# Latent weight tiles split ahead of the second rows; DVE scales the first half group; feed-forward ramp and bias rows reordered

## The chip, the cores and the metric

One Trainium2 chip, eight cores, one program on all of them. The metric is the device time in microseconds (us) of the slowest core. Each core has TensorE (PE, matmuls; PEld is its weight load), VectorE (DVE), ScalarE (ACT), GpSimd (POOL) and SyncE (SP, here only a DMA queue).

## What is computed

A decoder trunk of two layers on a sequence of 1024 rows of width 1024, conditioned by one vector. Layer 0 mixes with multi-head latent attention, layer 1 with sliding-window attention; each mixer is followed by a SwiGLU feed-forward of inner width 2816. The reference, cut to this:

```python
    cond = jax.nn.silu(c)
    for i in range(DEPTH):
        mod = (cond @ ada_w[i] + ada_b[i])[:, None, :]
        sh_m, sc_m, g_m, sh_f, sc_f, g_f = jnp.split(mod, 6, axis=-1)
        h = x * (1.0 + sc_m) + sh_m
        ...
        x = layer_norm(DEEPNORM_ALPHA * x + g_m * y, ln_mix_g[i], ln_mix_b[i])
        h = x * (1.0 + sc_f) + sh_f
        y = swiglu(h, ffn_w_gate[i], ffn_w_up[i], ffn_w_down[i])
        x = layer_norm(DEEPNORM_ALPHA * x + g_f * y, ln_ffn_g[i], ln_ffn_b[i])
```

In layer 0 the mixer first computes latents, `lat = h @ w_in`: 384 columns for queries, 256 + 64 for keys and values. In layer 1 it computes `qkv = h @ w_qkv + b_qkv` and ends with `o @ w_o + b_o`.

## The kernel before

Each core owns 128 rows of the output and, for layer 1, computes also the 128 rows before them; the latents of layer 0 are computed by each core for all 1024 rows, in four groups of 256 ("first" to "fourth rows" below). Nothing is exchanged between cores.

Every product is done in three matmuls (`three`, L395 to L397). A float32 operand is cut into a rounded part, written by ACT (`split`, L924; `w_rounded`), and a rest, written by DVE (`split`, L1265; `w_split`), and PE adds hi*hi, hi*lo and lo*hi. So each weight tile needs one ACT and one DVE instruction before PE may use it, and each tile of activations as well (L932 and L1311 for the rows `h`). Weight tiles have numbers in the order of use (`weight_tiles`); `LAND` gives the place where tile n lands by DMA and `SLOT` the place of its two parts. SP issues the load of a tile when DVE has split the one before it in the same place (`load_w`); ACT rounds a tile when PE has left its slot (`slot_done`).

The order of work on each engine is written out by hand, and an engine runs its list strictly in order. The parts that matter here:

**Latents.** DVE sums the adaLN shift and scale (`hmod`). Rows land in `xg`; POOL scales each group in eight instructions, one for each 128 channels (L1801, `h32_ok`), ACT rounds them in two halves (`round_h`), DVE writes the rests (`split_h`), each followed from the second rows on by one adaLN sum (`add_vec`, L1304). Between its scalings POOL issues the loads for these sums (`load_vec`, L1787), which wait for DVE (`vec_used`). PE computes the query latents of the first rows (two weight tiles), then the key/value latents of eight tiles of 128 rows (`kv_latent`, tiles 2 and 3). `lat_free` gives a bank back when DVE has copied it. Then come transposes of the normed latents (L456). SP loads the third rows once `h_split` is 2 and the fourth once it is 4, and then the query weights, tiles 4 to 6.

**Feed-forward.** For each unit u (block b = u // 2, rows t = u % 2 in layer 0) PE does `gate_up(u, 0)`, the transposes of unit u-1 (L680), `gate_up(u, 1)` and `down(u - 2)`. ACT and DVE do silu and the product `ff` (L1604), the rounding of the transposed product, the splits of coming tiles, and DVE also 48 adaLN sums for layer 1 (L1574) whose loads POOL issues (L1860). POOL meanwhile computes two residuals (`residual(t, 0)`, L1842 to L1845), loads LayerNorm rows, and then goes on with the adaLN loads. `xa_ok[1]`, set by the second residual, is waited for by DVE before the first tile of slot 3 (tile 19).

**Bias rows.** `bias` (L757) puts a bias row into a bank with a matmul of one row, as the start of an accumulation. `keep_clock` (L408) issues matmuls without use of their result.

Of the kernel before, what the change touches and what calls it, by code (L numbers as in the profile page):

```python
# [145 lines left out]
def build(nc, A):  # L146
    with ExitStack() as ctx:
# [135 lines left out]
        def banks(b, n=2):  # L283
# [13 lines left out]
        rows_in = [sem(f"rows_in{s}") for s in range(4)]  # L297
        (w_rounded, w_split, consts, const_r, cond_ok, ada0_used, fold0_mm, hmod_ok, ang_ok, trig_ok) = map(
            sem, "w_rounded w_split consts const_r cond_ok ada0_used fold0_mm hmod_ok ang_ok trig_ok".split())
        (h32_ok, h_round, h_split, qlat_mm, lat_mm, sq_ok, lat_free, rms_ok, q_norm, lat_norm, kr_ok, kr_round, kr_rest_ok) = map(  # L300
# [41 lines left out]
        def _(sp):  # L342
# [32 lines left out]
            for n in range(4, len(W)):  # L375
                if n == WT["w_gu", 0, 0, 0]:
                    sp.wait_ge(dense_mm, len(DENSE))
                    for t in range(2):
                        sp.dma_start(xa[t][:], A["xo"][t]).then_inc(xo_in, 16)
                load_w(n)  # L380
                if n == WT["w_qkv", 0]:
                    sp.wait_ge(ada1_used, 6 * KC)
                    sp.dma_start(b_row[:], A["b_qkv"]).then_inc(bias_in, 16)
                    sp.wait_ge(fold_mm, 2 * FI["D", 4] + 2)
                    sp.dma_start(bo_row[:], A["b_o"]).then_inc(bias_in, 16)
# [7 lines left out]
        def _(pe):  # L393
# [377 lines left out]
            for i in range(2):  # L771
                for k in range(2):
                    n = WT["w_qkv", 2 * i + k]
                    need_w(n)
                    pe.wait_ge(ht_split[0], 3 + k)
                    project(ps[:, 4 + i, :], 0, n, k).then_inc(sq_mm if k else sw_used, 1)
                    if (i, k) == (0, 0):
                        bias(ps[:, 5, :], b_row, BANK)
                    elif (i, k) != (1, 1):
                        bias(ps[:, i, :], b_row, WH * WD)  # L780
            keep_clock(8, 7)
            h_transposes(1, 1, 2)
            for t in range(2):
                for k in range(2):
                    n = WT["w_qkv", 4 + k]
                    need_w(n)
                    pe.wait_ge(ht_split[t], 3 + k)
                    mm = project(ps[:, t, :], t, n, k)
                    if k:
                        mm.then_inc(skv_mm, 1)  # L790
                    elif t:
                        mm.then_inc(sw_used, 1)
# [49 lines left out]
            for j in range(WKV):  # L842
# [12 lines left out]
                if j == 0:  # L855
                    window_scores(3)
                if j >= 2:
                    pe.wait_ge(so_split, j - 1)
                for a in range(2):
# [6 lines left out]

            pe.wait_ge(sexp_ok, WKV)
            for i in range(2):
                bias(ps[:, i, :], bo_row, i * BANK)
            pe.wait_ge(so_split, WKV)  # L870
# [16 lines left out]
        def _(act):  # L887
# [38 lines left out]
            def round_h(g):  # L926
                if g >= 2:
                    act.wait_ge(lat_mm, 2 * (g - 1))
                for i in range(2):
                    cs = slice(4 * i, 4 * i + 4)  # L930
                    act.wait_ge(h32_ok, KC * g + 4 * i + 4)
                    act.activation(h_hi[g % 2][:, cs, :], xg[:, g % 2, cs, :], ACT.Copy).then_inc(h_round, 1)  # L932
# [55 lines left out]
            split(1)  # L988
            round_h(1)
            split(2)  # L990
            split(3)
            q_squares(0)
            q_squares(1)
# [125 lines left out]
            def feed_forward(layer):  # L1119
# [10 lines left out]
                for u in range(nt * NF + 1):  # L1130
# [10 lines left out]
                    if layer and b + 1 < NF:  # L1141
                        split(WT["w_gu", 1, b + 1, 0])
                    act.wait_ge(gu_mm, u0 + u + 1)
                    if u >= 2:
                        act.wait_ge(gu_free, g0 + GN[layer]["U", u - 2] + 1)
                    act.activation(silu[:, u % 2, :], ps[:, 4 + n % 3, 0:FB], ACT.Silu).then_inc(silu_ok, 1)  # L1146
                    if layer == 0:
                        if u == 0:
                            round_ht(1, 0, 2)
                        split(WT["w_gu", 0, b + 1, t] if b + 1 < NF else WT["w_dn", 0, b] + t)  # L1150
                    else:
# [102 lines left out]
        def _(dve):  # L1254
# [25 lines left out]
            for u in range(2 * KC):  # L1280
# [13 lines left out]
                .then_inc(hmod_ok, 1)  # L1294

            def add_vec(s):

# [54 lines left out]
            split(1)  # L1352
            split_h(1)
            split(2)
            split(3)
            copy_q(0)
            copy_q(1)
# [203 lines left out]
            def feed_forward(layer):  # L1561
# [15 lines left out]
                for u in range(nt * NF + 1):  # L1577
# [21 lines left out]
                    if layer and b + 1 < NF:  # L1599
                        split(WT["w_gu", 1, b + 1, 0])  # L1600
                    dve.wait_ge(silu_ok, u0 + u + 1)
                    if u >= 2:
# [3 lines left out]
                    if layer == 0:  # L1606
                        if u == 0:
                            split_ht(1, 0, 2)
                        split(WT["w_gu", 0, b + 1, t] if b + 1 < NF else WT["w_dn", 0, b] + t)
                        done += ADA_FIRST[u]  # L1610
# [123 lines left out]
        def _(pool):  # L1734
# [63 lines left out]
            for g in range(4):  # L1798
                pool.wait_ge(x_in[g % 2], 16 * (g // 2 + 1))
                for c in range(KC):  # L1800
                    pool.tensor_scalar(xg[:, g % 2, c, :], xg[:, g % 2, c, :], hmod[:, 1, c:c + 1], hmod[:, 0, c:c + 1],  # L1801
# [81 lines left out]
            pool.wait_ge(h_ok[1], 2)  # L1883
            for t in range(2):
                residual(t, 0)
            for t in range(2):
# [97 lines left out]
```

## Time and profile before

| what | us |
|---|---|
| median of 3 runs | 711.96 |
| lowest, highest of them | 710.42, 713.84 |
| the profiled execution, whole | 705.59 |
| its span, first to last instruction, slowest core | 703.8 |
| spans of the eight cores | 700.6 to 703.8 |

The profile is of core 2, the slowest. Its times count from the first instruction of the span. "Busy" is the union of an engine's instructions; the idle time in a row is that of the engine just before the instruction, with what released it; a chain of waits follows the last instruction back from releaser to releaser. The matmuls' ends are modelled and overlap, so the distance between their starts tells more than one's length.

| core 2 | busy us | share of the span |
|---|---|---|
| PE | 614.0 | 87% |
| DVE | 539.4 | 77% |
| ACT | 315.1 | 45% |
| POOL | 190.6 | 27% |

### The profile page before, as it was taken

To read this page: it belongs to the slowest core of one execution; us is meant where nothing else is said; L and a number is where in the kernel's file an instruction comes from. 1 tells how busy PE (TensorE), PEld (TensorE's weight loads), DVE (VectorE), ACT (ScalarE), POOL (GpSimd) and SP (SyncE) were. 2 spreads that over 40 slices of the span, in tenths; PEclk is the share of its full clock that TensorE was granted. 3 is DMA by queue.
4 is the path that set the end of the run, shared out by engine and by line. 5 is a ranking of instruction groups with operands and counts; after the bars stand their busy time and mean duration, and the time that the engine had idled before them with its cause. 6 is when DMAs were issued, how large, how long until landed. Compare 5 with 4: busy or idle time off the path is not lost.

```text
span 703.8 us, 8028 instructions; the slowest of 8 cores (700.6 to 703.8 us)
## 1 busy us (share of the span) xinstructions
PE 614.0 (87%) x3018; PEld 512.4 (73%) x3018; DVE 539.4 (77%) x608; ACT 315.1 (45%) x430; POOL 190.6 (27%) x221
## 2 busy tenths in 40 slices
PE   0367898999999989888999999999999889999894
PEld 0366887789898877666778787787767657788683
DVE  4745867387676855786988888888798858889986
ACT  2124353454444433233343333343346746677671
POOL 7786620032121312647111114110000220007300
PEclk9998778778888999999999999999999999999998
DMA  8987347035152305946999998999453963899930
GB/s 241 344 297 254 100 142 238 1 97 173 67 174 71 109 31 139 321 139 199 303 329 333 336 331 295 314 341 325 173 177 125 317 225 121 271 334 341 340 147 30
DMA packets 29706, 152.15 MB, mean 216 GB/s; under 512 B 3890, under 2 KB 3938, under 8 KB 18660
## 3 DMA queue, kind: packets, MB, share of 16 engines
q1 hardware_dynamic: 16420, 105.40, 45.4%
q0 software_dynamic: 13248, 46.24, 20.6%
q8 instruction: 24, 0.39, 0.2%
q14 instruction: 14, 0.11, 0.1%
HBM read 151.10 MB, written 0.52 MB: 215 GB/s over the span
## 4 chain that ended last, share of the span: by engine, by line
PE 47%; DVE 27%; DMA 9%; ACT 6%; issue 6%; POOL 3%; SPq 1%; DVEq 0%; ACTq 0%
PE ps L395 15%; PE ps L397 14%; PE ps L396 14%; DVE w_lo L1265 7%; DVE acc L1304 4%; DMA xg<-in_xt 3%; DMA ln_b<-in_ln 2%; POOL xg L1801 2%; DVE row_max L1436 2%; DMA ada<-in_ada_w 2%; DMA ada_raw<-in_ada_w 2%; ACT w_hi L924 1%; DVE pt_lo L1449 1%; DVE k_lo L1431 1%; ACT prob L1052 1%
## 5 line engine op out<-in xcount | busy, mean ns | idle before, releaser
L1265 DVE TENSOR_TENSOR w_lo<-w_raw,w_hi 128x2048 fp32r<-128x2048 f32 (+2 forms) x89 | 208.9, 2354 | 37.2 <-ACT w_hi L924 36.8
L924 ACT ACTIVATE w_hi<-w_raw 128x2048 fp32r<-128x2048 f32 (+2 forms) x89 | 165.4, 1873 | 26.2 <-PE ps L397 24.9
L395 PE MATMUL ps<-w_hi,ht_hi 128*128 128x512 f32 x296 | 122.2, 413 | 10.2 <-DVE w_lo L1265 8.4
L397 PE MATMUL ps<-w_hi,ht_lo 128*128 128x512 f32 x296 | 116.4, 393 | 0.0
L396 PE MATMUL ps<-w_lo,ht_hi 128*128 128x512 f32 x296 | 116.3, 393 | 0.0
L395 PEld LDWEIGHTS ps<-w_hi,ht_hi 128*128 128x128 f32 x296 | 56.0, 189 | 27.6 <-DVE w_lo L1265 7.8
L397 PEld LDWEIGHTS ps<-w_hi,ht_lo 128*128 128x128 f32 x296 | 56.0, 189 | 12.3
L396 PEld LDWEIGHTS ps<-w_lo,ht_hi 128*128 128x128 f32 x296 | 56.1, 189 | 11.5 <-issue 1.2
L1860 POOL DMA_DIRECT2D ada_raw<-in_ada_w x48 | 25.9, 540 | 125.6 <-DVE acc L1574 79.1
L395 PE MATMUL ps<-w_hi,ft_hi 128*128 128x512 f32 x132 | 51.9, 393 | 1.4 <-DVE ft_lo L1582 1.0
L397 PE MATMUL ps<-w_hi,ft_lo 128*128 128x512 f32 x132 | 51.5, 390 | 0.0
L396 PE MATMUL ps<-w_lo,ft_hi 128*128 128x512 f32 x132 | 51.4, 389 | 0.0
L1127 ACT ACTIVATE ft_hi<-ps 128x256 fp32r<-128x256 f32 x33 | 12.6, 383 | 73.1 <-PE ps L680 73.1
L1819 POOL TENSOR_SCALAR prob<-prob,row_inv 128x1024 f32<-128x1024 f32 (+1 forms) x16 | 17.0, 1061 | 103.8 <-DVE row_inv L1443 103.8
L1574 DVE SCALAR_TENSOR_TENSOR acc<-ada_raw,cond,acc 128x1024 f32<-128x1024 f32 x32 | 40.9, 1278 | 2.0 <-DMA ada_raw<-in_ada_w 1.2
L1304 DVE SCALAR_TENSOR_TENSOR acc<-ada_raw,cond,acc 128x1024 f32<-128x1024 f32 x32 | 42.0, 1312 | 0.1
L1146 ACT ACTIVATE silu<-ps 128x256 f32<-128x256 f32 x33 | 12.7, 384 | 62.5 <-PE ps L397 62.5
L1052 ACT ACTIVATE prob<-ps,neg_max 128x1024 f32<-128x1024 f32 (+1 forms) x16 | 17.0, 1062 | 51.7 <-DVE neg_max L1437 51.7
L395 PE MATMUL ps<-w_hi,h_hi 128*128 128x320 f32 (+1 forms) x80 | 28.7, 359 | 12.0 <-DVE h_lo L1311 6.8
L1787 POOL DMA_DIRECT2D ada_raw<-in_ada_w x32 | 18.4, 574 | 53.7 <-DVE acc L1304 48.4
L416 PE MATMUL ps<-ones,acc 128*128 128x1 f32 x32 | 7.1, 352 | 29.3 <-DVE acc L1287 29.3
L1801 POOL TENSOR_SCALAR xg<-xg,hmod 128x256 f32<-128x256 f32 x32 | 31.1, 981 | 0.9 <-DMA xg<-in_xt 0.6
(277 smaller groups left out, 1397.1 us busy)
## 6 DMA issues: line engine op xcount, KB each, us to landing
w_raw<-in_w_gu SPq DMA_DIRECT2D x44, 1024.0 KB, 10.2
ada_raw<-in_ada_w POOLq DMA_DIRECT2D x80, 512.0 KB, 7.7
w_raw<-in_w_dn SPq DMA_DIRECT2D x22, 1024.0 KB, 10.0
ada<-in_ada_w SPq DMA_DIRECT2D x16, 512.0 KB, 10.9
w_raw<-in_w_o SPq DMA_DIRECT2D x8, 1024.0 KB, 7.5
w_raw<-in_w_qkv SPq DMA_DIRECT2D x6, 1024.0 KB, 6.9
xg<-in_xt SPq DMA_DIRECT2D x4, 1024.0 KB, 10.3
w_raw<-in_w_qb SPq DMA_DIRECT2D x3, 768.0 KB, 8.2
```

The costliest lines, as they stand in the source:

```text
L395: pe.matmul(out, stat[0], mov[0], start=first, stop=False, skip_group_check=True)
L396: pe.matmul(out, stat[0], mov[1], start=False, stop=False, skip_group_check=True)
L397: return pe.matmul(out, stat[1], mov[0], start=False, stop=last, skip_group_check=True)
L924: act.activation(w_hi[SLOT[n]][:, 0:width], land[LAND[n]][:, 0:width], ACT.Copy).then_inc(w_rounded, 1)
L1052: act.activation(prob[:, t, t * P:SEQ], banks(2 * t)[:, t * P:SEQ], ACT.Exp, bias=neg_max[:, col:col + 1], scale=MLA_SCALE, accum_out=row_ ...
L1265: dve.tensor_tensor(w_lo[SLOT[n]][:, 0:width], land[LAND[n]][:, 0:width], w_hi[SLOT[n]][:, 0:width].bitcast(F32), ALU.subtract).then_inc(w ...
L1304: dve.scalar_tensor_tensor(acc[q][:], ada_raw[:, s % 2, :], cond[:, kc:kc + 1], acc[q][:], ALU.mult, ALU.add).then_inc(vec_used, 1)
L1574: dve.scalar_tensor_tensor(late_acc[v], late_raw[slot], cond[:, kc:kc + 1], late_acc[v], ALU.mult, ALU.add).then_inc(ada1_used, 1)
L1787: pool.dma_start(ada_raw[:, s % 2, :], A["ada_w"][layer, which, s % KC]).then_inc(ada_in[s % 2], 16)
L1801: pool.tensor_scalar(xg[:, g % 2, c, :], xg[:, g % 2, c, :], hmod[:, 1, c:c + 1], hmod[:, 0, c:c + 1], ALU.mult, ALU.add).then_inc(h32_ok, 1)
L1819: pool.tensor_scalar(prob[:, t, t * P:SEQ], prob[:, t, t * P:SEQ], row_inv[:, col:col + 1], 1.0, ALU.mult, ALU.mult).then_inc(p_ok[t], 1)
L1860: pool.dma_start(late_raw[k % 4], A["ada_w"][layer, which, k % KC]).then_inc((ada1_in + ada_in)[k % 4], 16)
```

## The change

It has five parts.

1. **First half of the first rows on DVE.** DVE scales channels 0 to 3 of the first rows (`scale_h`, semaphore `first_rows`) before its first weight split; POOL scales channels 4 to 7 only. ACT waits for `first_rows` before its first rounding.
2. **Latent weights first.** ACT and DVE do the splits of tiles 2 and 3 before the rounding and the rests of the second rows.
3. **SP waits** for the fourth rows to land (`x_in[1]` at 32) before it loads tile 4.
4. **Feed-forward ramp of layer 0.** At u = 1, tile `w_gu 0,1,1` is split ahead of silu (ACT) and of `ff` (DVE). POOL's second residual waits until DVE has split tile `w_dn 0,0`.
5. **Bias rows of layer 1.** The `b_qkv` row of bank 1 moves behind the transposes of the second tile of rows; the two `b_o` rows move into the window loop, at j = 2 and 3.

```diff
@@ SP
+                if n == 4:
+                    sp.wait_ge(x_in[1], 32)
                 load_w(n)
@@ PE, layer 1
                     if (i, k) == (0, 0):
                         bias(ps[:, 5, :], b_row, BANK)
-                    elif (i, k) != (1, 1):
-                        bias(ps[:, i, :], b_row, WH * WD)
+                    elif (i, k) == (0, 1):
+                        bias(ps[:, 0, :], b_row, WH * WD)
             keep_clock(8, 7)
             h_transposes(1, 1, 2)
+            bias(ps[:, 1, :], b_row, WH * WD)
@@
                 if j >= 2:
+                    pe.wait_ge(sexp_ok, 3)
+                    bias(ps[:, j - 2, :], bo_row, (j - 2) * BANK)
                     pe.wait_ge(so_split, j - 1)
@@
-            pe.wait_ge(sexp_ok, WKV)
-            for i in range(2):
-                bias(ps[:, i, :], bo_row, i * BANK)
             pe.wait_ge(so_split, WKV)
@@ ACT, round_h
-                    act.wait_ge(h32_ok, KC * g + 4 * i + 4)
+                    if g or i:
+                        act.wait_ge(h32_ok, KC * g + 4 * i)
+                    else:
+                        act.wait_ge(first_rows, 4)
@@ ACT, and alike on DVE with split_h
             split(1)
-            round_h(1)
             split(2)
             split(3)
+            round_h(1)
@@ ACT, and alike on DVE ahead of silu_ok
+                    if layer == 0 and u == 1:
+                        split(WT["w_gu", 0, 1, 1])
                     act.wait_ge(gu_mm, u0 + u + 1)
@@
-                        split(WT["w_gu", 0, b + 1, t] if b + 1 < NF else WT["w_dn", 0, b] + t)
+                        if u != 1:
+                            split(WT["w_gu", 0, b + 1, t] if b + 1 < NF else WT["w_dn", 0, b] + t)
@@ DVE
+            def scale_h(g, c):
+                return dve.tensor_scalar(xg[:, g % 2, c, :], xg[:, g % 2, c, :], hmod[:, 1, c:c + 1], hmod[:, 0, c:c + 1],
+                                         ALU.mult, ALU.add)
+
+            dve.wait_ge(hmod_ok, 2)
+            dve.wait_ge(x_in[0], 16)
+            for c in range(4):
+                scale_h(0, c).then_inc(first_rows, 1)
@@ POOL
-                for c in range(KC):
+                for c in range(0 if g else 4, KC):
@@
-            for t in range(2):
-                residual(t, 0)
+            residual(0, 0)
+            pool.wait_ge(w_split, WT["w_dn", 0, 0] + 1)
+            residual(1, 0)
```

How the instructions stand. DVE in the latents, before (a row is a line, an operation, out<-in with shapes, and the semaphores waited for; `h_lo_85` are the first rows, `h_lo_86` the second):

```order
L1293 SCALAR_TENSOR_TENSOR hmod<-ps,ada_b 128x8
L1265 TENSOR_TENSOR w_lo<-w_raw,w_hi 128x1536 [waits w_rounded]
L1311 TENSOR_TENSOR h_lo_85<-xg,h_hi_83 128x1024 [waits h_round] x2
L1265 TENSOR_TENSOR w_lo<-w_raw,w_hi 128x1536 [waits w_rounded]
L1311 TENSOR_TENSOR h_lo_86<-xg,h_hi_84 128x1024 [waits h_round]
L1304 SCALAR_TENSOR_TENSOR acc_53<-ada_raw,cond,acc_53 128x1024 [waits ada_in0,ab_in]
L1311 TENSOR_TENSOR h_lo_86<-xg,h_hi_84 128x1024 [waits h_round]
L1304 SCALAR_TENSOR_TENSOR acc_53<-ada_raw,cond,acc_53 128x1024 [waits vec_used,ada_in1]
L1265 TENSOR_TENSOR w_lo<-w_raw,w_hi 128x1280 [waits w_rounded] x2
```

The same place in the change (its line numbers run 8 to 20 higher):

```order
L1301 SCALAR_TENSOR_TENSOR hmod<-ps,ada_b 128x8
L1305 TENSOR_SCALAR xg<-xg,hmod 128x256 [waits x_in0,hmod_ok]
L1305 TENSOR_SCALAR xg<-xg,hmod 128x256 x3
L1273 TENSOR_TENSOR w_lo<-w_raw,w_hi 128x1536 [waits w_rounded]
L1328 TENSOR_TENSOR h_lo_85<-xg,h_hi_83 128x1024 [waits h_round] x2
L1273 TENSOR_TENSOR w_lo<-w_raw,w_hi 128x1536 [waits w_rounded]
L1273 TENSOR_TENSOR w_lo<-w_raw,w_hi 128x1280 [waits w_rounded] x2
L1328 TENSOR_TENSOR h_lo_86<-xg,h_hi_84 128x1024 [waits h_round]
L1321 SCALAR_TENSOR_TENSOR acc_53<-ada_raw,cond,acc_53 128x1024 [waits ada_in0,ab_in]
L1328 TENSOR_TENSOR h_lo_86<-xg,h_hi_84 128x1024 [waits h_round]
L1321 SCALAR_TENSOR_TENSOR acc_53<-ada_raw,cond,acc_53 128x1024 [waits vec_used,ada_in1]
```

Four scalings stand ahead of the first split, and the two splits of 128x1280 (tiles 2 and 3) now stand ahead of the rests of the second rows and of the two adaLN sums between them. ACT's list moves in the same way.

DVE in the ramp, before, from the rests of the second tile of rows at u = 0 (the split right behind them is tile 15; `ft_lo` belongs to the unit before; the two splits of the row with x2 further down are tiles 16 and 17):

```order
L1557 TENSOR_TENSOR ht_lo<-ps,ht_hi 128x4x128 [waits ht_round1] x2
L1265 TENSOR_TENSOR w_lo<-w_raw,w_hi 128x2048 [waits w_rounded]
L1582 TENSOR_TENSOR ft_lo<-ps,ft_hi 128x256 [waits ft_round]
L1604 TENSOR_TENSOR ff<-silu,ps 128x256 [waits silu_ok]
L1265 TENSOR_TENSOR w_lo<-w_raw,w_hi 128x2048 [waits w_rounded] x2
L1582 TENSOR_TENSOR ft_lo<-ps,ft_hi 128x256 [waits ft_round]
L1574 SCALAR_TENSOR_TENSOR ada_acc<-ada_raw,cond,ada_acc 128x1024 [waits ada1_in0,ab1_in]
```

The same place in the change:

```order
L1574 TENSOR_TENSOR ht_lo<-ps,ht_hi 128x4x128 [waits ht_round1] x2
L1273 TENSOR_TENSOR w_lo<-w_raw,w_hi 128x2048 [waits w_rounded]
L1599 TENSOR_TENSOR ft_lo<-ps,ft_hi 128x256 [waits ft_round]
L1273 TENSOR_TENSOR w_lo<-w_raw,w_hi 128x2048 [waits w_rounded]
L1623 TENSOR_TENSOR ff<-silu,ps 128x256 [waits silu_ok]
L1273 TENSOR_TENSOR w_lo<-w_raw,w_hi 128x2048 [waits w_rounded]
L1599 TENSOR_TENSOR ft_lo<-ps,ft_hi 128x256 [waits ft_round]
L1591 SCALAR_TENSOR_TENSOR ada_acc<-ada_raw,cond,ada_acc 128x1024 [waits ada1_in0,ab1_in]
```

One of the two splits, tile 16, now stands ahead of the product `ff` of u = 1; tile 17 stays behind it.

POOL from the second residual of layer 0 on, in the change (`neg_mean` opens it; before, its first row waits for `h_ok1` alone):

```order
L1862 TENSOR_SCALAR neg_mean<-mean_var,rstd 128x1 [waits h_ok1,w_split]
L1863 TENSOR_SCALAR xa_106<-res_108,rstd,neg_mean 128x1024 [waits pool_own]
L1864 TENSOR_TENSOR xa_106<-xa_106,ln_g_101 128x1024 [waits pool_own]
L1865 TENSOR_TENSOR xa_106<-xa_106,ln_b_103 128x1024 [waits pool_own]
L1847 DMA ln_g_101<-in_ln 128x1024 [waits xa_ok1,xa_ok0]
L1847 DMA ln_b_103<-in_ln 128x1024
L1880 DMA ada_raw<-in_ada_w 128x1024 [waits ada1_used] x28
```

Nothing is reordered here, but the LayerNorm rows and 28 adaLN loads stand behind the new wait.

## Rows read from the trace of the kernel before

**Rows 1.** page: span, and busy us (share) xinstructions of each engine

```profile
span 703.8 us, 8028 instructions; the slowest of 8 cores (700.6 to 703.8 us)
...
PE 614.0 (87%) x3018; PEld 512.4 (73%) x3018; DVE 539.4 (77%) x608; ACT 315.1 (45%) x430; POOL 190.6 (27%) x221
```

**Rows 2.** timeline, PE, latents: start, us, engine line op out<-in xcount [idle <-releaser]

```profile
43.20 0.69 PE L395 MATMUL ps<-w_hi,h_hi 128*128 128x384 f32 x1 [6.80 <-DVE h_lo L1311]
...
59.72 0.61 PE L395 MATMUL ps<-w_hi,h_hi 128*128 128x320 f32 x1 [5.17 <-DVE w_lo L1265]
```

**Rows 3.** chain of waits, 0 to 140 us: start us, us, what

```profile
22.99 22.82 DMA xg<-in_xt
45.91 3.65 POOL xg L1801 x4
...
50.16 4.18 POOL xg L1801 x4
...
73.27 3.35 POOL xg L1801 x4
...
77.21 4.74 POOL xg L1801 x4
...
86.82 1.94 PE ps L456 x8
```

**Rows 4.** timeline, PE, ramp of layer 0's feed-forward

```profile
313.58 0.38 PE L680 MATMUL ps<-ident,ff 128*128 128x128 f32 x2
...
322.09 0.65 PE L395 MATMUL ps<-w_hi,ht_hi 128*128 128x512 f32 x1 [2.44 <-DVE w_lo L1265]
...
326.53 0.44 PE L395 MATMUL ps<-w_hi,ft_hi 128*128 128x512 f32 x1
```

**Rows 5.** timeline, PE, around the bias rows of layer 1

```profile
531.22 0.50 PE L395 MATMUL ps<-w_hi,ht_hi 128*128 128x512 f32 x1 [0.92 <-DVE w_lo L1265]
...
572.67 1.98 PE L757 MATMUL ps<-bo_row,ones 1*128 1x512 f32 x4
```

**Rows 6.** timeline, DVE, latents

```profile
20.86 0.98 DVE L1284 TENSOR_SCALAR acc<-ada,cond 128x1024 f32<-128x1024 f32 x1 [0.35 <-DMA ada<-in_ada_w]
...
36.66 1.75 DVE L1265 TENSOR_TENSOR w_lo<-w_raw,w_hi 128x1536 fp32r<-128x1536 f32 x1
...
58.09 2.88 DVE L1265 TENSOR_TENSOR w_lo<-w_raw,w_hi 128x1280 fp32r<-128x1280 f32 x2
```

**Rows 7.** tile xg: duration ns min/median/max, first and last start us

```profile
L1801 POOL TENSOR_SCALAR xg<-xg,hmod x32: 544/556/4148, 37.4 to 80.2; 128x256 f32<-128x256 f32 x32
...
L1311 DVE TENSOR_TENSOR h_lo<-xg,h_hi x8: 1212/1225/1568, 41.6 to 83.1; 128x1024 fp32r<-128x1024 f32 x8
```

**Rows 8.** timeline, POOL, latents

```profile
72.63 0.59 POOL L1787 DMA_DIRECT2D ada_raw<-in_ada_w  x1 [8.11 <-DVE acc L1304]
```

**Rows 9.** DMA that POOL issued at 61.7 us: KB, us to landing

```profile
ada_raw<-in_ada_w POOLq DMA_DIRECT2D x1, 512.0 KB, 9.4
```

**Rows 10.** timeline, DVE, ramp

```profile
318.97 7.44 DVE L1265 TENSOR_TENSOR w_lo<-w_raw,w_hi 128x2048 fp32r<-128x2048 f32 x2 [1.39 <-ACT w_hi L924]
```

**Rows 11.** chain of waits, 308 to 330 us

```profile
314.19 0.23 PE ps L396
```

**Rows 12.** stretches: busy us of PE, PEld, DVE, ACT, POOL; PEclk, DMA share, GB/s

```profile
320.00:330.00 10.00, 7.91 (x27) 6.27 (x28) 10.00 (x5) 1.39 (x3) 9.36 (x4) 0.83 0.58 200
360.00:370.00 10.00, 9.59 (x40) 6.88 (x39) 8.83 (x8) 2.93 (x4) 1.18 (x3) 1.00 0.99 347
```

**Rows 13.** timeline, POOL, residuals of layer 0

```profile
311.54 2.40 POOL L1844 TENSOR_TENSOR xa<-xa,ln_g 128x1024 f32<-128x1024 f32 x1
...
324.34 4.33 POOL L1845 TENSOR_TENSOR xa<-xa,ln_b 128x1024 f32<-128x1024 f32 x1
```

**Rows 14.** timeline, DVE, an adaLN sum in the full stretch

```profile
360.71 1.28 DVE L1574 SCALAR_TENSOR_TENSOR ada_acc<-ada_raw,cond,ada_acc 128x1024 f32<-128x1024 f32 x1 [0.71 <-DMA ada_raw<-in_ada_w]
```

**Rows 15.** timeline, DVE, the last o_lo of the window attention

```profile
573.59 0.85 DVE L1701 TENSOR_TENSOR o_lo<-ps,o_hi 64x256 fp32r<-64x256 f32 x2 [1.20 <-ACT o_hi L1223]
```

More of the change, by code:

```diff
@@ L297, in build @@
         rows_in = [sem(f"rows_in{s}") for s in range(4)]
-        (w_rounded, w_split, consts, const_r, cond_ok, ada0_used, fold0_mm, hmod_ok, ang_ok, trig_ok) = map(
-            sem, "w_rounded w_split consts const_r cond_ok ada0_used fold0_mm hmod_ok ang_ok trig_ok".split())
+        (w_rounded, w_split, first_rows, consts, const_r, cond_ok, ada0_used, fold0_mm, hmod_ok, ang_ok, trig_ok) = map(
+            sem, "w_rounded w_split first_rows consts const_r cond_ok ada0_used fold0_mm hmod_ok ang_ok trig_ok".split())
         (h32_ok, h_round, h_split, qlat_mm, lat_mm, sq_ok, lat_free, rms_ok, q_norm, lat_norm, kr_ok, kr_round, kr_rest_ok) = map(
@@ L1352, in _ @@
             split(1)
-            split_h(1)
             split(2)
             split(3)
+            split_h(1)
             copy_q(0)
@@ L1600, in feed_forward @@
                         split(WT["w_gu", 1, b + 1, 0])
+                    if layer == 0 and u == 1:
+                        split(WT["w_gu", 0, 1, 1])
                     dve.wait_ge(silu_ok, u0 + u + 1)
@@ L1608, in feed_forward @@
                             split_ht(1, 0, 2)
-                        split(WT["w_gu", 0, b + 1, t] if b + 1 < NF else WT["w_dn", 0, b] + t)
+                        if u != 1:
+                            split(WT["w_gu", 0, b + 1, t] if b + 1 < NF else WT["w_dn", 0, b] + t)
                         done += ADA_FIRST[u]
```

## The prediction

> **What bounds the kernel now.** I read the page first: TensorE (PE) is busy 87% of a 703.8 us span, VectorE (DVE) 77% [rows 1]. A change of order can only win where PE is idle or at the low clock, so I went to PE's rows that have an idle time, and then to the chain of waits. The edits touch four stages. The latent stage (span time 36 to 90) has the large holes: PE waits 6.80 us until 43.20 for h_lo, and 5.17 us before 59.72 for a weight split [rows 2]. Between those and the latent transposes at 86.82 the chain runs through GpSimd (POOL), which scales each group of rows in eight instructions of 128x256 [rows 3]. The reader should see that PE does not end this stage. The feed-forward ramp of layer 0 has one hole, 2.44 us before 322.09, again for a weight split [rows 4]. The bias rows of layer 1 stand where PE waits anyway [rows 5].
>
> **The first rows.** DVE gains four scalings of 128x256 ahead of the first weight split. One of four times the width took 0.98 us [rows 6]; with three more fixed parts I estimate 1.3 us for the four. From 36.7, where DVE now begins that split [rows 6], the sum is 1.3 + 1.75 for the split + 1.22 for h_lo [rows 6, 7] = 41.0, and PE starts at 41.2 for 43.20 [rows 2]: 2.0 us. ScalarE's rounding hides beside the split. POOL's remaining four scalings take 0.556 us each when nothing holds them, but one took 4.148 [rows 7], across three DVE instructions in a row. DVE is now without a gap until 41.1, so I place them from 41.2 to 43.1, against 43.6 before; the second half of the first rows is ready 0.5 us sooner, before PE needs it.
>
> **The weight splits ahead of the second rows.** The two splits of the key/value latent weights took 2.88 us together, from 58.09 [rows 6], behind work on the second rows. Moved ahead, the first stands at 47.5 to 49.0 and the second, whose slot PE must leave first, at about 49.9 to 51.3. PE finishes the query latents 11.3 us after their start as before, at 52.5, and finds both done: the 5.17 us hole goes. Two of the key/value latents then run to 59.5. Read by PE alone the third would start 8.8 us sooner.
>
> **What takes part of it back.** The same move puts DVE's splits over POOL's scaling of the second rows, which starts when they land at 45.91 [rows 3] and cannot start sooner. Its halves took 3.65 and 4.18 us [rows 3]. I let the first scaling wait until 49.0 and a later one until 51.3: first half ready at 52.2 (49.5 before), second at 57.0 (54.3). h_lo, an adaLN sum and the copies then end at 62.3, so the third latent starts 5.9 us sooner, not 8.8. The third rows are scaled by 66.8, and the adaLN load that waited 8.11 us for DVE until 72.63 [rows 8] goes out at 66.8, 5.8 sooner. The fourth rows took 3.35 and 4.74 us with a load between [rows 3]; with one more scaling held I get 76.6 for 81.95, and the transposes at 81.4 for 86.82 [rows 3]: **5.4 us**.
> If POOL instead got in between any two DVE instructions, the first scaling of the second rows would run at 47.5, not 49.0, and later ones about one instruction sooner; the stage would gain 6.5 us. I forecast without it, as the 4.148 us scaling was passed over twice.
> The Trainium skill (SBUF — State Buffer, section "SBUF: two separate sides") says that DVE and GpSimd share one port pair, that whichever starts first has it for its whole instruction, and that the other fully blocks. Taking turns in that way is the first half of rival (1).
>
> **The added queue wait.** SP holds the query weights, and all weight loads behind them, until the fourth rows have landed, at about 65 in my schedule. Their first split comes some 20 us after that: nothing. In exchange the adaLN load that took 9.4 us [rows 9] beside them should take 4 to 5. At 9.4 it would end after DVE is ready for it, so this edit protects about 2 us and adds none.
>
> **The ramp.** At step u=1 the split of the second gate/up tile moves ahead of silu and of the product ff. Its slot is free at 313.5, where PE turns to the transposes [rows 4]. ScalarE rounds it by 316.3; DVE splits it from 316.4, after ft_lo. Beside POOL's residual it takes some 3.1 instead of 2.3 us (a pair of splits there took 7.44 [rows 10]), so it ends at 319.6 and ff at 320.0, which holds PE's transposes 0.6 us. PE starts the second half of gate/up(2) at 320.4 for 322.09 [rows 4]. Without the hole I expect 0.23 us a matmul [rows 11]: twelve are done at 323.2, where the next began at 326.53 [rows 4]; 1.6 us of that is clock (0.83 granted over these 10 us [rows 12]). The down tile's split is done by 322.2, as POOL's second residual is held until then. Gain at that point: 3.3 us.
> That residual ended at 328.67, its last tensor_tensor taking 4.33 us where an undisturbed one took 2.40 [rows 13]. Held until 322.2, with DVE half idle behind it, it ends at 329 to 330. So the LayerNorm rows and the next adaLN load, queued behind it on POOL, go out no sooner than before, while DVE wants that load 3.3 us sooner. From 340 to 490 the DMA engines are full (0.99 of the time, 347 GB/s [rows 12]) and DVE already waits for adaLN tiles as they land [rows 14]. Bounds: all 3.3 us kept, or 2.8 given back. PE itself waited little in this stretch, so part should show; nearest to the one 0.71 us wait of [rows 14] I take **2.6 us**.
>
> **The bias rows.** One of b_qkv moves into the gap before 531.22, where PE waits 0.92 us [rows 5] for a split at the end of a chain on DVE: nothing. The two of b_o take PE 1.98 us from 572.67 [rows 5], and the last o_lo, which PE needs anyway, ends at 574.44 [rows 15]: at most 0.2 us. Put one each into two earlier waits for DVE they are covered there; if that cover were gone, each would cost 1.0 us. PE now idles before the output projection, so its clock may fall or rise at another point: 1.5 us either way, taken as 0.
>
> **Sum.** 5.4 + 2.6 + 0 = 8.0 us. What follows each stage keeps its waits, and later loads are tied to splits, so the gains shift the rest whole. The profiled execution took 705.59 us (span 703.8) and would take 697.6. It stands 6.4 us under the median of the runs shown, 711.96; I take the difference off that: **704.0 us**.
>
> **Rivals.**
> (1) POOL is held less. Taking turns, the latent stage gives 6.5; not held at all, PE sets it and it gives 8.5. With 3.3 from the ramp this is 9.8 to 11.8 us; at its far end 700.2. For: most scalings ran at 0.556. Against: the 4.148.
> (2) The DMA engines take the ramp back: 5.4 + 0.5, 706.1. For: rows 12 and 14. Against: weight tiles are issued sooner too, into a slice where DMA was busy 0.58 of the time [rows 12].
> (3) POOL's fourth rows end the latent stage with only PE's earlier start won, and the ramp is taken back: 2 + 0.5, 709.5, within 0.5%.
> (4) Slower: POOL starved at the start. DVE is nearly unbroken from 36.7 to 51.3. Each scaling held like the 4.148 one costs 3.6 us on the chain; it needs over three beyond my schedule (8.0, and the 3.6 of 0.5%, make 11.6) to end slower, and four give 718. Against: such a hold needs three DVE instructions without a gap, and the new order has two such places.
> That the edits do not do what they say is excluded by the order of instructions.
>
> **The numbers.** Forecast 0.48 (701 to 707 by itself), (1) 0.20, (2) 0.13, (3) 0.13, (4) 0.06. A difference below 0.5% (3.6 us) cannot be told from none by a measurement of this kernel. Faster by more: 0.78, all but a little of the first three; within: 0.16; slower: 0.06. The range of 8 in 10 takes (1), (2) and part of (3): 699 to 709.
>
> **What would show it.** PE's first latent matmul at 41.2; no wait before the key/value latents; second rows scaled at about 57; transposes near 81.4. In the ramp: the second half of gate/up(2) without a wait over 1 us, and of 3.3 us gained there 2.6 left at the end of layer 0's feed-forward. Wrong: second rows scaled by 55 (rival 1), PE waiting over 2 us between 345 and 490 (rival 2), transposes later than 84 (rivals 3 and 4).

## The result and the profile after

The changed kernel took **703.48 us** (median of 4 runs, 702.57 to 705.79), the kernel before 711.19 us (4 runs, 709.70 to 713.84): ratio 0.9892, 95% interval 0.9853 to 0.9932. Taken again later, beside the last experiments, the ratio was 0.9954 (0.9927 to 0.9980). Both intervals lie below 1, so both say faster, by about 1% and 0.5%. Together they say some 0.65% (each weighted by its interval), 4.6 us, so the first value alone probably flatters the change. Runs in which a die was slowed down at a lower clock are left out of every comparison, here and below.

| | before | after |
|---|---|---|
| profiled execution, us | 705.59 | 703.74 |
| its span, slowest core | 703.8 (core 2) | 702.0 (core 0) |
| spans of the eight cores | 700.6 to 703.8 | 689.4 to 702.0 |
| modulation vector to first PE matmul | 6.5 | 4.9 |
| modulation vector to latent transposes, median of cores | 51.2 | 45.4 |
| transposes of the second tile of rows to first down matmul, layer 0 | 18.1 to 21.5 | 15.1 to 15.6 |

The three last lines are differences of times within each core of the profiled execution; "modulation vector" is the moment when DVE has written `hmod`. First the spans of the cores, after:

```profile
core 0: 702.0 us, clock 0.975
core 1: 690.8 us, clock 0.977
core 2: 690.4 us, clock 0.973
core 3: 701.1 us, clock 0.977
core 4: 700.6 us, clock 0.974
core 5: 692.3 us, clock 0.977
core 6: 689.4 us, clock 0.980
core 7: 697.6 us, clock 0.980
```

Against the same cores of before, four are 8 to 13 us shorter (1, 2, 5 and 6), and the others between 4 us shorter and 1.4 us longer; the metric is the slowest. Much of this distance is older than the ramp: at the transposes of the second tile of rows, the ramp's start, the cores already stand 10.0 us apart (297.1 us in core 6, 307.1 in core 4), against 5.4 in the kernel before (303.6 to 309.0). At the end it is 12.6. Which stage between the latent transposes (81.6 to 84.8) and the ramp pulls them apart stays open.

PE of core 0 in the latents, after: only rows with an idle time (in brackets) stand here. The middle row is the third key/value latent.

```profile
42.78 0.69 PE L397 MATMUL ps<-w_hi,h_hi 128*128 128x384 f32 x1 [5.27 <-DVE h_lo L1328]
...
62.76 0.41 PE L397 MATMUL ps<-w_hi,h_hi 128*128 128x320 f32 x1 [2.91 <-issue]
83.03 1.55 PE L458 MATMUL ps<-ident,lat 128*128 128x128 f32 x8 [3.77 <-DVE qt_lo L1389]
```

The 5.17 us wait before the key/value latents [rows 2] is gone; 2.91 us of waiting stand before the third ones, and the transposes come at 83.03 for 86.82 [rows 3], though this core got its modulation vector 1.1 us later. The chain of waits of the same stretch:

```profile
24.30 22.30 DMA xg<-in_xt
46.59 0.10 issue
46.69 5.75 POOL xg L1821 x4
...
53.04 4.21 POOL xg L1821 x4
...
57.85 4.19 POOL xg L1821 x4
...
62.62 4.92 POOL xg L1821 x4
...
68.14 4.20 POOL xg L1821 x4
72.34 8.06 DMA ada_raw<-in_ada_w
80.40 0.03 issue
80.42 1.28 DVE acc L1321
81.71 1.19 DVE qt_lo L1389 x3
```

Read it downwards: from 46.69 to 72.34 POOL scales without a break, 26 us for 20 scalings and the loads between them, and the load that it sends at 72.34 lands at 80.40. DVE came free of its rests at 80.46, so load and DVE end the stage together. An earlier start of PE would not move this chain. DVE's work does: the 20 scalings took 23.3 us, and at the 0.55 us of the undisturbed ones they would take 11; the rest is POOL held beside DVE. An instruction of scaling took 0.54 to 3.22 us:

```profile
L1821 POOL TENSOR_SCALAR xg<-xg,hmod x28: 544/687/3217, 38.5 to 77.1; 128x256 f32<-128x256 f32 x28
```

The ramp, after: PE, then DVE, then POOL, each from its timeline.

```profile
317.53 0.44 PE L682 MATMUL ps<-ident,ff 128*128 128x128 f32 x2 [1.44 <-DVE ff L1623]
317.72 0.48 PE L397 MATMUL ps<-w_hi,ht_hi 128*128 128x512 f32 x1
...
320.56 0.39 PE L397 MATMUL ps<-w_hi,ft_hi 128*128 128x512 f32 x1
```

```profile
309.54 3.18 DVE L1273 TENSOR_TENSOR w_lo<-w_raw,w_hi 128x2048 fp32r<-128x2048 f32 x1 [1.11 <-ACT w_hi L926]
312.64 0.41 DVE L1599 TENSOR_TENSOR ft_lo<-ps,ft_hi 128x256 fp32r<-128x256 f32 x1
312.98 4.16 DVE L1273 TENSOR_TENSOR w_lo<-w_raw,w_hi 128x2048 fp32r<-128x2048 f32 x1
317.06 0.41 DVE L1623 TENSOR_TENSOR ff<-silu,ps 128x256 f32<-128x256 f32 x1
317.39 2.28 DVE L1273 TENSOR_TENSOR w_lo<-w_raw,w_hi 128x2048 fp32r<-128x2048 f32 x1
```

```profile
308.16 2.41 POOL L1864 TENSOR_TENSOR xa<-xa,ln_g 128x1024 f32<-128x1024 f32 x1
310.65 4.34 POOL L1865 TENSOR_TENSOR xa<-xa,ln_b 128x1024 f32<-128x1024 f32 x1
319.77 0.26 POOL L1862 TENSOR_SCALAR neg_mean<-mean_var,rstd 128x1 f32<-128x1 f32 x1 [4.78 <-DVE w_lo L1273]
...
327.79 0.62 POOL L1847 DMA_DIRECT2D ln_g<-in_ln  x1 [0.56 <-POOL xa L1865]
...
334.92 0.54 POOL L1880 DMA_DIRECT2D ada_raw<-in_ada_w  x1 [0.99 <-DVE ada_acc L1591]
```

The hole before gate/up(2) [rows 4] is gone: twelve matmuls run from 317.72 to 320.56 without a wait. The new ramp also takes nearly the same in every core, while the old one took 20.6 to 21.5 us in the three cores that came to it first (0, 5 and 6) and 18.1 to 18.2 in the other five: in that execution the old ramp drew the cores together, from 5.4 us apart to 2.3, and the new one leaves the 10.0 us as they are. But POOL sends the LayerNorm rows 7.2 us behind the first down matmul now; in before its residual ended 2.1 us behind it (328.67 [rows 13], 326.53 [rows 4]), with the same 0.56 us to the load 2.7. What that costs is seen in the waits of DVE and PE between 325 and 372 us: core 0, which comes late, then core 1, which comes early.

```profile
DVE ada_acc L1591 <- DMA ada_raw<-in_ada_w: 6.3, 4, 2.6
...
PE ps L397 <- DVE w_lo L1273: 3.9, 3, 2.3
```

```profile
DVE ada_acc L1591 <- DMA ada_raw<-in_ada_w: 2.5, 3, 1.1
```

Core 1 has no such row of PE. The four adaLN loads that follow the LayerNorm rows (sent from 328.9 us on in core 0, from 324.2 in core 1) took this long, least, median and most, in core 0 and in core 1:

```profile
DMA to landing us min/median/max: 10.8/12.4/15.4
```

```profile
DMA to landing us min/median/max: 7.3/7.5/8.5
```

Core 0 reached its first down matmul at 320.6, core 1 at 315.8; cores 3, 4 and 7 at 317.7 to 322.7, cores 2, 5 and 6 at 312.7 to 315.9. The cores that come early to the stretch of full DMA engines get their tiles sooner, and those that come late wait: PE of 0, 3, 4 and 7 loses 2.3 to 4.4 us between 340 and 363 us, that of the other four at most 0.2. Being late is not the whole of it, as core 4 came last and lost least.

From 325 to 335 us cores 1, 2, 5 and 6 moved 360, 377, 327 and 381 GB/s, while 0, 3, 4 and 7 moved 100, 143, 116 and 224; from 335 to 345 all eight moved 309 to 345. The late four are one of each pair of neighbours (0 and 1, 2 and 3, 4 and 5, 6 and 7). This is no accident of one run. In 10 of the 13 compared runs of the changed kernel, and in 40 of 50 when the variants below that keep the new order of the splits in both stages are counted in, the four slowest cores are one of each such pair. By chance it would be 23%; no other way to pair the cores reaches more than 26 of the 50, and the kernel before shows it in 19 of 77. Within a pair the two spans differ by 9.7 us in the changed kernel and by 3.1 before (medians).

### The profile page after: what moved, and what is told of

It reads as the page before. It is cut to its first block, busy times and chain, and to the rows that moved or that the text cites. A ratio compares the mean times of both kernels' runs of the same rounds, so it can differ in the third digit from the quotient of the medians.

```text
span 702.0 us, 8031 instructions; the slowest of 8 cores (689.4 to 702.0 us)
## 1 busy us (share of the span) xinstructions
PE 600.8 (86%) x3018; PEld 498.1 (71%) x3018; DVE 538.3 (77%) x612; ACT 314.6 (45%) x430; POOL 191.5 (27%) x217
## 4 chain that ended last, share of the span: by engine, by line
PE 48%; DVE 23%; DMA 12%; issue 5%; ACT 5%; POOL 5%; SPq 1%; DVEq 0%; ACTq 0%; POOLq 0%
PE ps L397 15%; PE ps L399 14%; PE ps L398 14%; DVE w_lo L1273 7%; DMA ada_raw<-in_ada_w 4%; POOL xg L1821 3%; DMA xg<-in_xt 3%; DVE acc L1321 3%; DMA ln_b<-in_ln 3%; DMA ada<-in_ada_w 2%; DVE row_max L1453 1%; PE ps L631 1%; DVE ht L1568 1%; DVE ht L1566 1%; ACT w_hi L926 1%
## 5 line engine op out<-in xcount | busy, mean ns | idle before, releaser
L1880 POOL DMA_DIRECT2D ada_raw<-in_ada_w x48 | 25.9, 540 | 125.4 <-DVE acc L1591 79.4
L397 PE MATMUL ps<-w_hi,h_hi 128*128 128x320 f32 (+1 forms) x80 | 27.0, 338 | 8.2 <-DVE h_lo L1328 5.3
L1821 POOL TENSOR_SCALAR xg<-xg,hmod 128x256 f32<-128x256 f32 x28 | 33.0, 1184 | 1.8 <-DMA xg<-in_xt 1.5
L397 PEld LDWEIGHTS ps<-w_hi,ft_hi 128*128 128x128 f32 x132 | 24.8, 188 | 10.8 <-DVE w_lo L1273 4.2
```

Source lines behind the costliest of these rows:

```text
L397: pe.matmul(out, stat[0], mov[0], start=first, stop=False, skip_group_check=True)
L1880: pool.dma_start(late_raw[k % 4], A["ada_w"][layer, which, k % KC]).then_inc((ada1_in + ada_in)[k % 4], 16)
```

## The experiments

Ratios are to the kernel before on the same chip, with 95% intervals. "Transposes" is the start of the latent transposes after the modulation vector, median of the eight cores. "Spread" is the span of the slowest core less that of the fastest, median of the compared runs; "mean core" the mean of the eight spans, likewise. All of these are worked out from the starts in the traces and the spans listed with the runs. The first four rows were measured on one chip, the next four on a second and the last four on a third, so ratios of different groups compare less well than those within one.

| kernel | ratio | transposes | mean core | spread |
|---|---|---|---|---|
| before again | 1.0002 (0.9966 to 1.0037) | 51.2 | 703.6 | 8.9 |
| latent part | 0.9919 (0.9885 to 0.9953) | 44.6 | 697.7 | 8.9 |
| ramp | 1.0014 (0.9984 to 1.0043) | 51.1 | 702.1 | 13.4 |
| bias rows | 1.0012 (0.9964 to 1.0060) | 51.2 | 704.6 | 9.5 |
| rows later | 0.9940 (0.9900 to 0.9980) | 45.4 | 699.1 | 13.4 |
| no hold | 0.9927 (0.9901 to 0.9953) | 45.7 | 696.7 | 15.8 |
| no queue wait | 0.9908 (0.9873 to 0.9944) | 47.5 | 697.7 | 13.2 |
| ScalarE scales | 0.9919 (0.9889 to 0.9949) | 44.8 | 696.8 | 16.1 |
| after again | 0.9954 (0.9927 to 0.9980) | 44.9 | 697.5 | 15.7 |
| order only | none, two runs to compare | 45.9 | 698.3 | 15.5 |
| scaling only | 0.9998 (0.9967 to 1.0029) | 50.5 | 702.5 | 12.1 |
| ScalarE scales, no ramp | 0.9912 (0.9875 to 0.9948) | 44.3 | 696.6 | 9.8 |

### Before again

No edit.

> The kernel before, unchanged, to see how far its eight cores stand apart from run to run. In the profile of before the cores end within 3.2 us of each other (700.6 to 703.8); in that of after they fall into two groups (689.4 to 692.3, and 697.6 to 702.0). Theory A (the change pulls the cores apart, and those that come late lose time in the stretch with full DMA engines): before keeps its cores within 4 us in every run and its ratio is 1.000 within 0.003. Theory B (the groups are there in both kernels, and the profiled run of before was a lucky one): spreads of 8 to 12 us show in runs of before as well.

Neither theory as it was worded. Theory A wanted before within 4 us in every run, and no run was (4.1 to 13.4): the spread was 8.9 us, and 6.9 over the other runs of the kernel before in the same comparison, so the 3.2 us of the profiled execution was a narrow one, as theory B has it. But the first four runs of the changed kernel stand at 11.3 to 14.2, so the medians do differ, as theory A has it; single runs of the two kernels overlap. Ratios of single kernels carry 0.3 to 0.4% of doubt here.

### The latent part alone

The parts 1, 2 and 3 of the change on the kernel before.

> Latent stage alone: VectorE scales half of the first rows, two weight splits go ahead of the second rows, the query weights wait for the fourth rows; ramp and bias rows as before. My sum: 5.4 us of the whole, ratio 0.992, transposes of the latents 5.4 us sooner after the modulation vector than before. Rival (what is won early is lost where the DMA engines are full): transposes as early, but the slowest core gains only 1 to 3 us, ratio 0.996 to 0.998, with waits of PE over 2 us in all between 340 and 370 us.

0.9919: 5.8 us of 711, my 5.4 within 0.4 us, with an interval of 2.4 us either way. The mean core gained 5.8 us too (703.5 for before in this comparison). No core had a wait of PE over 0.25 us between 341 and 500: the rival is out.

### The ramp alone

Part 4 on the kernel before.

> Feed-forward ramp of layer 0 alone: the split of the second gate/up tile one step sooner, POOL's second residual held for the down tile's split. My sum: 3.3 us sooner at the first down tile, 2.6 us in the end, ratio 0.996. Rival 2 (the DMA engines take it back): 3.3 us at the down tile, 0.5 us in the end, ratio 0.999, with waits of PE for weight splits between 340 and 370 us.

Nothing that can be told in the slowest core (the interval ends at a gain of 1.1 us, so the 2.6 us are out), 1.4 us in the mean core, and the spread doubled from 6.9 to 13.4 us. At the down tile the gain is there (15.0 to 15.7 us from the transposes in all cores). Between 340 and 370 the PE of five cores (those with the first down matmul after 323) then waited 1.5 to 3.8 us for splits, and those waited for adaLN tiles; the other three waited at most 0.8. This is rival 2's mechanism, at its full price.

### The bias rows alone

Part 5 on the kernel before.

> The bias rows of layer 1 alone. My sum: 0, ratio 1.000 within 0.002 (1.5 us either way for the clock). If the 1.98 us of the two b_o rows were on the path, it would be 1 to 2 us faster, ratio 0.997 to 0.998; if the cover in the two earlier waits were missing, 1 to 2 us slower.

No difference that can be told. Neither of the two prices of 1 to 2 us shows.

### LayerNorm rows sent later

```diff
-            load_rows(2)
             for k in range(4, 4 * KC):
+                if k == 20:
+                    load_rows(2)
                 load_late(k)
```

> The changed kernel, with the two loads of LayerNorm rows (1 MB) that POOL issues ahead of the fifth adaLN load of layer 1 moved behind the twentieth (their first reader stands at 453 us). Theory C (the full DMA engines take the ramp's gain back, in the cores that come late): 1 MB less in the stretch from 328 to 345 us, about 3 us at 347 GB/s; the waits of PE between 340 and 370 us, 3 to 5 us in four cores of the changed kernel, fall to 0 to 2, and the slowest core ends 1 to 3 us sooner, about 701 to 702. Rival (those waits come from where the loads stand on POOL, behind the held residual, and not from bandwidth): the fifth load goes out only 1.2 us sooner, the waits stay at 2 to 4 us, and the time stays at 703 to 704.

The waits of PE between 340 and 370 fell to 0 to 1.5 us in every core, which is theory C's sign and not the rival's: the two loads caused them. But the gain did not come: the loads only moved the wait to where they now stand, in all eight cores (2.6 to 4.1 us each, at 403 to 418, where PE of the changed kernel waits in none). Core 0, waits of PE and of DVE between 395 and 425:

```profile
PE ps L397 <- DVE w_lo L1273: 1.8, 1, 1.8
PE ps L682 <- DVE ff L1623: 1.2, 1, 1.2
```

```profile
DVE acc L1591 <- DMA ada_raw<-in_ada_w: 7.3, 4, 3.2
```

In this stretch a megabyte has no free place. That before, the hole which the ramp edit closed gave it the time, is the likely reading; no run shows it.

### Without the hold of POOL's second residual

```diff
             residual(0, 0)
-            pool.wait_ge(w_split, WT["w_dn", 0, 0] + 1)
             residual(1, 0)
```

> The changed kernel without the hold of POOL's second residual: it starts as soon as the first has ended. My working: the down tile's split runs beside it and takes up to 2 us longer, the loads behind it go out 0 to 1 us sooner; 0 either way, 703 to 705. If the hold is what makes the adaLN loads late (waits of 3 to 5 us of PE between 340 and 370): these go, and it is 2 us faster, 701 to 702. If the hold protects the ramp as the change means it: first down matmul 1 to 2 us later in every core, 704 to 706.

First down matmul 15.6 us after the transposes in all eight cores, as with the hold; loads sent 0.8 us sooner; five cores still wait 2.7 to 4.7 us. The hold neither protects the ramp nor makes the waits.

### Without SP's wait

```diff
-                if n == 4:
-                    sp.wait_ge(x_in[1], 32)
```

> The changed kernel without SP's wait for the fourth rows. My prediction: this wait protects about 2 us, since the adaLN load beside the query weights then takes 9.4 us and ends after VectorE is ready for it: latent transposes 2 us later, 705 to 706. Rival: that load is hidden anyway, and the fourth rows (66.3 us landed) were no later for it: no change, 703 to 704.

The stage is 2.1 us longer (47.5 for 45.4), as the prediction had it, and the first exponential of attention is as much later (97.3 us after the modulation vector for 95.2, median of the cores). DVE waits 2.0 to 3.7 us for an adaLN load in every core; core 2:

```profile
70.42 1.28 DVE L1319 SCALAR_TENSOR_TENSOR acc<-ada_raw,cond,acc 128x1024 f32<-128x1024 f32 x1 [1.98 <-DMA ada_raw<-in_ada_w]
```

At the end of the program the 2 us cannot be told: 0.9908 lies between the two values of the changed kernel, which were taken in other comparisons.

### Order only, scaling only

Order only drops part 1 of the change, scaling only drops part 2 (both keep the ramp and SP's wait).

> The changed kernel with the first rows scaled by POOL alone, as before; the splits stay ahead of the second rows. My sum has POOL's scaling of the later rows set the end of the latent stage, so PE's earlier start is worth nothing at its end: PE starts 6.5 us after the modulation vector instead of 4.9, transposes within 1 us of the changed kernel's 45.4 us after that vector, ratio as the changed kernel's within 0.002. Rival (PE's start carries through): transposes 1.6 us later, 1.6 us slower.

> The changed kernel with the splits of the key/value latent weights behind the second rows, as before; VectorE still scales half of the first rows. PE starts 4.9 us after the modulation vector, but waits 6 to 8 us before the key/value latents, as their weights are split after the second rows: transposes 50 to 51 us after that vector as in the kernel before, 5 us slower than the changed kernel, ratio 0.997 to 1.000. Rival (the scaling on VectorE is what frees POOL and gives the stage its gain): transposes at 46 to 48, ratio 0.993 or under.

PE of core 2, idle times only, first order only, then scaling only:

```profile
43.56 0.69 PE L397 MATMUL ps<-w_hi,h_hi 128*128 128x384 f32 x1 [6.80 <-DVE h_lo L1316]
...
82.96 1.52 PE L458 MATMUL ps<-ident,lat 128*128 128x128 f32 x8 [3.82 <-DVE qt_lo L1377]
```

```profile
43.20 0.69 PE L397 MATMUL ps<-w_hi,h_hi 128*128 128x384 f32 x1 [5.89 <-DVE h_lo L1328]
...
59.91 0.60 PE L397 MATMUL ps<-w_hi,h_hi 128*128 128x320 f32 x1 [6.27 <-DVE w_lo L1273]
88.05 1.87 PE L458 MATMUL ps<-ident,lat 128*128 128x128 f32 x8 [4.17 <-DVE qt_lo L1389]
```

The order of the splits, beside SP's wait, which both keep, gives 5.3 of the stage's 5.8 us (51.2 to 45.9), the scaling on DVE 0.5 with it and 0.7 without. With the scaling alone PE starts sooner and only waits longer in front of the key/value latents. Of order only the time itself stays open, with two runs; its traces carry the verdict.

### ScalarE takes half of POOL's scaling

```diff
             def round_h(g):
+                if g:
+                    act.wait_ge(x_in[g % 2], 16 * (g // 2 + 1))
+                    for c in range(4):
+                        act.activation(xg[:, g % 2, c, :], xg[:, g % 2, c, :], ACT.Identity, bias=hmod[:, 0, c:c + 1],
+                                       scale=hmod[:, 1, c:c + 1]).then_inc(first_rows, 1)
@@ POOL
-                for c in range(0 if g else 4, KC):
+                for c in range(4, KC):
```

> The changed kernel, with ScalarE scaling four of the eight chunks of the second, third and fourth rows ahead of its rounding, and POOL the other four. Theory (POOL's scaling, passed over beside VectorE's splits, sets the latent stage): the 2.9 us wait of PE for the third latents goes, transposes 3 to 5 us sooner after the modulation vector (45.2 now, 40 to 42 then), 700 us in the end or a little under. Rival: the fourth rows' landing (66 us) and the queue behind ScalarE's added work (4 x 0.4 us a group) set the stage next: transposes 0 to 2 us sooner, 702 to 704.

The wait before the third latents went in every core, but the median of the transposes came only 0.6 us sooner (44.8 for 45.4), as the rival had it: 42.0 to 43.1 us in cores 2, 4 and 6, 44.8 to 46.2 in the other five. It is not the landing of the fourth rows, which the rival named, that parts them: in cores 0 and 2 ScalarE began to scale these rows at 68.64 and 68.45, after they had landed (66.2 and 63.7). What parts them is an adaLN load, for which DVE waits before it can write the last rests. First core 0, then core 2:

```profile
78.64 1.28 DVE L1326 SCALAR_TENSOR_TENSOR acc<-ada_raw,cond,acc 128x1024 f32<-128x1024 f32 x1 [4.24 <-DMA ada_raw<-in_ada_w]
```

```profile
75.18 1.28 DVE L1326 SCALAR_TENSOR_TENSOR acc<-ada_raw,cond,acc 128x1024 f32<-128x1024 f32 x1 [0.96 <-DMA ada_raw<-in_ada_w]
```

Both loads were sent at the same time (67.24 and 67.05); they took 11.4 and 8.1 us. After 72 us DVE waits for such loads 3.65 to 4.35 us in cores 0, 1, 3, 5 and 7, and 0 to 1.6 in 2, 4 and 6. So with POOL relieved the adaLN load ends the stage. The instruction took 0.59 us, not the 0.4 of the expectation.

```profile
L932 ACT ACTIVATE xg<-xg,hmod x12: 585/588/590, 50.7 to 69.9; 128x256 f32<-128x256 f32 x12
```

### The changed kernel again, and ScalarE's scaling without the ramp

> The changed kernel once more, beside the three below and the kernel before on one chip. Its first ratio was 0.9892 (0.9853 to 0.9932), that of the latent part alone 0.9919 (0.9885 to 0.9953), that of the ramp alone 1.0014. If the parts add up as the parts alone say, it comes to 0.992 within 0.003; if the ramp keeps the 2.6 us of my sum, to 0.989 or under.

> A try for a better kernel: ScalarE scales four chunks of each later group of rows, the latent part and the bias rows as in the changed kernel, the ramp as in the kernel before. With ScalarE's scaling the transposes of the latents came 42.0 to 46.2 us after the modulation vector (44.1 to 47.4 in the changed kernel). If the ramp's edit brings nothing in the end, this is as fast as the changed kernel or 1 to 2 us faster, with no waits of PE over 2 us in all between 340 and 500; if the ramp keeps 2.6 us, it is 1 to 2 us slower than with it.

The changed kernel's 0.9954 is on the side of "the parts add up as alone" (0.992), not on that of a ramp that keeps 2.6 us. Without the ramp edit the try reached 0.9912 on the same chip, with a spread of 9.8 us for 15.7. Between 340 and 500 no core's PE waited over 0.7 us for splits; core 4 waited 1.4 us once for `ff`, as cores of the kernel before do. It is ahead of the changed kernel by 0.4%, less than the two intervals together can vouch for; the latent part alone (0.9919) does as well as far as these runs can tell.

## Why the prediction was right, and where it was not

**The time.** 703.48 us stands beside 704.0 in the first comparison. It is right there partly by luck: the second comparison puts the change at 3.3 us, and the part that was to give the other 2.6 us gives none that can be told.

**First rows.** The start of PE was won by 1.5 us (4.9 us after the modulation vector for 6.5, rounded), not 2.0: DVE's four scalings took 2.03 us beside POOL's own, not my 1.3.

**Splits ahead, and what POOL takes back.** Right, with 1.1 us of later modulation vector in core 0: second rows scaled at 57.3 (57.0 foreseen), third at 67.5 (66.8), fourth at 77.6 (76.6), transposes at 83.03 (81.4). The stage gave 5.8 to 6.3 us by the cores' medians, and 5.8 us of time in the kernel with this part alone; 5.4 were forecast. Order only and scaling only show that it is the place of the splits, and not PE's earlier start, that shortens the stage. That POOL's chain sets the end is read from the chain of waits; relieving POOL won 0.6 us by the median, so the adaLN load stands close behind it.

**POOL against DVE.** The forecast without turns between back-to-back DVE instructions held: the longest scaling took 3.22 us, from 39.8 on, over DVE's split at 39.85 and its rests at 41.51, and one took 2.83 us over the pair of splits at 46.01. In the ramp POOL did get its turn. There `ft_lo`, which reads PSUM (`ps`), stands between the two splits, and the rows agree to 0.2 us with exclusive turns: DVE's split of 309.54, 2.28 us by itself, ends at 312.72, and POOL's end at 310.57 plus 2.28 is 312.85; POOL's add of 310.65 ends at 314.99, and 312.72 plus its undisturbed 2.40 [rows 13] is 315.12; DVE's next split ends at 317.14, and 314.99 plus 2.28 is 317.27. By the Trainium skill (SBUF — State Buffer, section "SBUF: two separate sides") whichever of the two starts first holds the shared port pair for its whole instruction and the other blocks; the rows of this stretch agree. The 3.22 us scaling adds that POOL can be passed over between two DVE instructions in a row. The ramp's sum had priced the split of tile 16 beside POOL at 3.1 us; with a whole turn of POOL in front of it, it took 4.16.

**The queue wait.** Right for the stage, of which it protects 2.1 us; in the time nothing can be told. The load it was to help, sent at 61.99 in core 0, took 5.7 us, where 4 to 5 were foreseen and 9.4 measured before. But the next two, sent at 67.50 and 72.34, now stand beside the query weights and took 10.5 and 8.1 us, where the two sent at 72.63 and 76.58 before took 3.5 and 3.6. The prediction had no term for them, and the second is the load at the end of the chain of waits above.

**The ramp: the step that failed.** The step from "PE itself waited little in this stretch" to 2.6 of 3.3 us kept was wrong. At the down tile 2.6 us were won at least (18.1 to 15.6; 3.3 foreseen). Of these, 1.6 us came from the twelve matmuls at the higher clock, as foreseen, and 1.0 from their earlier start, where 1.7 were foreseen: the split of tile 16 took 4.16 us, so that PE waited 1.44 us for ff and not 0.6. But in the end nothing that can be told stayed in the slowest core. Two LayerNorm rows and four adaLN loads were now asked for within 7.1 us (core 0, 327.79 to 334.92), where they had been asked for over 11.7 (core 2 of before, 329.23 to 340.95), and the four loads took 10.8 to 15.4 us each for 7.3 to 10.1; the late cores gave it all back at 340 to 363 us. That was rival (2) for this one term, with its sign of PE waiting over 2 us there, and by the run of the ramp alone (1.0014) it left nothing, where I had left it 0.5 us. Whether fewer adaLN sums in the first steps of the feed-forward would keep the gain was not tried. The wait of DVE in [rows 14] was read as small; it could have been read as a sign that this queue had no slack.

**Not foreseen at all:** that the cores do not gain alike. The ramp won 2.6 us or more in each core at its down tile and nothing in the slowest at the end. Mostly one core of each pair of neighbours is early and the other late. The early ones moved 327 to 381 GB/s while their neighbours were still in the ramp and asked for little, and all moved 309 to 345 once both asked. That speaks for neighbours taking bandwidth from each other, the early one having its tiles before the other asks. No run kept one core of a pair idle, so this is argued and not shown.

**The bias rows.** Nothing, as forecast.

## What to carry to other kernels

Take the chain of waits, not the busiest engine: a stage ended by POOL's scaling is shortened by what lies around that chain, and an earlier start of PE only becomes a longer wait. When a chain is relieved, look for what ends just beside it: here an adaLN load. Closing a hole in front of a stretch where the DMA engines are full bought nothing here, and moving a megabyte further back in that stretch only moved the wait. On several cores look at the span of every core and at its spread: a change can help the mean core and not the metric.

## What the runs showed of the hardware

Four loads of 512 KB issued within 6 us took 7.3 to 8.5 us in core 1 and 10.8 to 15.4 in its neighbour, core 0, which sent them 5 us later, in the same execution. Which cores are the late ones changes from run to run (0, 3, 4 and 7 in the first, 1, 2, 4 and 7 in the third), but they are mostly one of each pair of neighbours. The granted clock of the kernel before differs between cores of one execution for 80 us and more (core 6, then core 2 of before again, 260 to 340 us; the clock is the third number from the end):

```profile
260.00:340.00 80.00, 76.47 (x324) 61.33 (x323) 52.24 (x60) 27.57 (x32) 38.25 (x34) 0.81 0.60 191
```

```profile
260.00:340.00 80.00, 73.60 (x332) 57.31 (x330) 56.77 (x62) 30.03 (x33) 38.06 (x36) 0.94 0.64 196
```

Core 6 stood at 0.81 in each 20 us of it, and so did its neighbour 7, while cores 4 and 5 of the same die stood at 0.91 to 1.00. Core 6 then ended at 708.8 us and core 2 at 703.5. In the changed kernel PE stood at 0.94 from 60 to 260 us where the profiled execution of before had 0.79 (60 to 140 us) and 0.85 (140 to 260); whether the order of work or chance decides that stays open, as the kernel before also ran at 0.93 and above in some cores. The gain does not come from it: among cores with a mean granted clock of 0.96 or more, on the chip of the first four experiments, the mean span was 702.6 us in the kernel before (166 spans) and 697.6 with the latent part alone (66). Below 0.96 it was 708.2 (42) and 699.1 (22).
